# The last two experts of a mixture stage: summed in PSUM by one-hot products in place of a scatter to memory

## The diff under test

The last two of the 16 experts of a stage (`SPREAD`) are no longer scattered. X is loaded back once the first 14 scatters have landed and the buffers under X are read; each tile of X is put into two banks of PSUM by a product with the identity, and the last two experts' rows are added there by a product with a one-hot matrix (`pick_s`, `pick_p`, built by comparing token numbers with the experts' indices). LayerNorm's statistics and normalisation read PSUM. The last down product of a stage goes to banks 0 and 1 and waits for the hidden rows alone. Transposes use three banks instead of six, and the gate rows for the SSD layer move behind the dt products.

```diff
+        def turn_bank(b, t, h):
+
+            if b % 2 == 0:
+                return (4, 5, 0)[(2 * t + h) % 3]
+            return {1: ((4, 5), (2, 3), (0, 1)), 3: ((4, 5), (6, 7), (2, 3))}[b][t % 3][h]
+
+        def sum_banks(t):
+
+            return ((2, 3), (6, 7))[t % 2]
+
+        def down_bank(E):
+
+            return 6 if E % EXPERTS < EXPERTS - 1 else 0
...
+            def x_reload(L):
+
+                if L >= 0:
+                    sp.wait_ge(s["scattered"], 16 * SCATTERED * (L + 1))
+                    last = [n for n in range(ENTRIES) if n % NE in (IN_X, IN_X + 1)][-1]
+                    sp.wait_ge(s["ent_done"], ENTRIES * L + last + 1)
                 for t in range(NT):
                     sp.dma_start(X[:, t, :], z_rows[t * P:(t + 1) * P, :]).then_inc(x_back[t], 16)
...
+                if b % 2 == 0:
+                    if t == 1:
+                        pe.wait_ge(s["out_ready"], out_count(EXPERTS * (b // 2)))
+                    if t >= 1:
+                        pe.wait_ge(s["turn_a"], 4 * n)
+                    if t >= 2:
+                        pe.wait_ge(s["turn_v"], 4 * (n - 1))
+                elif t >= 3:
...
                 pe.wait_ge(s["hidT_ready"], 12 * (E + 1))
-                if E:
-                    pe.wait_ge(s["out_ready"], 5 * E)
+                b0 = down_bank(E)
+                if b0 == 0:
+                    pe.wait_ge(s["hid_ready"], 2 * (E + 1))
+                elif E:
+                    pe.wait_ge(s["out_ready"], out_count(E))
...
+            def sum_x(L, t):
+
+                b = 2 * L + 2
+                pe.wait_ge(x_back[t], 16 * (b - 1))
+                if t == 0:
+                    pe.wait_ge(s["hid_ready"], 2 * EXPERTS * (L + 1))
+                if t == 1:
+                    pe.wait_ge(s["out_ready"], out_count(EXPERTS * (L + 1) - 1))
+                if t >= 2:
+                    pe.wait_ge(s["ln_normed"], turn_n(b, t - 2) + 1)
+                for h in range(2):
+                    pe.matmul(bank[sum_banks(t)[h]][:, :], ident, X[:, t, h * 512:(h + 1) * 512], start=True, stop=False)
+
+            def sum_out(L, t):
+
+                if t == 0:
+                    pe.wait_ge(s["picks_ready"], 2 * (L + 1))
+                done = out_count(EXPERTS * (L + 1) - 1)
+                for h in range(2):
+                    n = slice(h * 512, (h + 1) * 512)
+                    out = bank[sum_banks(t)[h]][:, :]
+                    if t < NS:
+                        pe.wait_ge(s["out_ready"], done + (1 if h == 0 else 4))
+                        ins = pe.matmul(out, pick_s[:, t * P:(t + 1) * P], out_s[:, n], start=False, stop=True)
+                    else:
+                        pe.wait_ge(s["out_ready"], done + OUT_LAST)
+                        ins = pe.matmul(out, pick_p[0:48, :], out_p[0:48, n], start=False, stop=True)
+                ins.then_inc(s["route_mm"], 1)
...
                 down(EXPERTS * (L + 1) - 1)
+                sum_x(L, 0)
+                sum_x(L, 1)
+                sum_out(L, 0)
+                sum_out(L, 1)
...
-            pe.wait_ge(s["hid_ready"], 2 * EXPERTS)
-            gates(2, 0)
...
-            pe.wait_ge(s["gate_ready"], 12)
-            pe.wait_ge(s["scattered"], 16 * EXPERTS)
-            keep_busy(2, 4)
+            turn(2, 0)
+            sum_x(0, 2)
+            sum_out(0, 2)
             pe.wait_ge(s["ssdp_loaded"], 32)
-            turn(2, 0)
             for t in range(1, NT):
                 turn(2, t)
+                if t + 2 < NT:
+                    sum_x(0, t + 2)
+                    sum_out(0, t + 2)
                 dt_part(t - 1)
             dt_part(NT - 1)
+            gates(2, 4)
...
             for t in range(NT):
                 turn(2 * DEPTH, t)
+                if t + 2 < NT:
+                    sum_x(1, t + 2)
+                    sum_out(1, t + 2)
...
-                A((xn if b == 1 else X)[:, t, :], X[:, t, :], ACT.Identity, bias=nmean[:, 1, t:t + 1], scale=r)\
-                    .then_inc(s["ln_normed"], 1)
+                if b % 2:
+                    for h in range(2):
+                        ins = A((xn if b == 1 else X)[:, t, h * 512:(h + 1) * 512], bank[sum_banks(t)[h]][:, :], ACT.Identity,
+                                bias=nmean[:, 1, t:t + 1], scale=r)
+                        if h == 0:
+                            step(ins)
+                    step.sync()
...
+            def picks(L):
+
+                E, ps = EXPERTS - SPREAD, slice(CAP_S, SLOTS)
+                step(V.memset(small[:, 0, 0:2], -1.0))
+                step.sync()
+                for i in range(SPREAD):
+                    step(V.tensor_copy(slot_s[CAP_S * i:CAP_S * (i + 1), :], slot_i[0:CAP_S, E + i:E + i + 1]))
+                    step(V.tensor_scalar(slot_p[32 * i:32 * i + CAP_P, :], slot_i[ps, E + i:E + i + 1],
+                                         -float(SAMPLE), None, ALU.add))
+                step.sync()
+                dve.wait_ge(s["cst_loaded"], 16 * (L + 2))
+                last = [n for n in range(ENTRIES) if n % NE == NE - 1][-1]
+                dve.wait_ge(s["ent_done"], ENTRIES * L + last + 1)
+                V.tensor_scalar(pick_s, token, slot_s, None, ALU.is_equal).then_inc(s["picks_ready"], 1)
+                V.tensor_scalar(pick_p, token[:, 0:P], slot_p, None, ALU.is_equal).then_inc(s["picks_ready"], 1)
+
+            def last_evac(E):
+
+                dve.wait_ge(s["ent_done"], entry("d", E, KC // 2 - 1) + 1)
+                i, b0, ps = E % EXPERTS - SCATTERED, down_bank(E), slice(CAP_S, SLOTS)
+                if i == 0:
+                    step(V.memset(out_p[0:48, :], 0.0))
+                    step.sync()
+                o, q = CAP_S * i, slice(32 * i, 32 * i + CAP_P)
+                so = slice(o, o + CAP_S)
+                hi = slice(96, 96 + CAP_P)
+                V.tensor_tensor(out_s[so, 0:512], bank[b0][0:CAP_S, :], g80[0:CAP_S, 0:512], ALU.mult).then_inc(s["out_ready"], 1)
+                V.tensor_tensor(out_s[so, 512:768], bank[b0 + 1][0:CAP_S, 0:256], g80[0:CAP_S, 512:768], ALU.mult)\
+                 .then_inc(s["out_ready"], 1)
+                for j in range(2):
+                    V.tensor_tensor(out_s[o + 32 * j:o + 32 * j + 32, 768:D], bank[b0][96:128, 256 * j:256 * j + 256],
+                                    gq[96:128, 0:256], ALU.mult).then_inc(s["out_ready"], 1)
+                V.tensor_tensor(out_p[q, 0:512], bank[b0][ps, :], g80[ps, 0:512], ALU.mult).then_inc(s["out_ready"], 1)
+                V.tensor_tensor(out_p[q, 512:768], bank[b0 + 1][ps, 0:256], g80[ps, 512:768], ALU.mult).then_inc(s["out_ready"], 1)
+                V.tensor_tensor(out_p[q, 768:D], bank[b0 + 1][hi, 0:256], gq[hi, 256:512], ALU.mult).then_inc(s["out_ready"], 1)
...
             def turned_stats(b, t):
 
-                dve.wait_ge(x_back[t], 16 * b)
+                dve.wait_ge(s["route_mm"], 10 * (b // 2) + 6 + t)
                 ln_stats(b, t)
 
-            wx_rest(0, 0)
-            wx_rest(0, 1)
             turned_stats(1, 0)
             turned_stats(1, 1)
             for t in range(2, NT):
                 turned_stats(1, t)
                 turn_evac(2, t - 2)
+                if t > 2:
+                    wx_rest(0, t - 3)
```

More of the change, by code:

```diff
@@ L76, in entry, with out_count, scatter_count @@
     return ENTRIES * (E // EXPERTS) + STREAM.index((kind, E % EXPERTS, k))
+SPREAD = 2
+SCATTERED = EXPERTS - SPREAD
+OUT_OPS, OUT_LAST = 5, 7
+def out_count(E):
+    L, e = E // EXPERTS, E % EXPERTS
+    return L * (OUT_OPS * SCATTERED + OUT_LAST * SPREAD) + OUT_OPS * min(e, SCATTERED) + OUT_LAST * max(0, e - SCATTERED)
+def scatter_count(E):
+    return SCATTERED * (E // EXPERTS) + min(E % EXPERTS, SCATTERED)
 def entry_landed(n):
@@ L138, in sync, with build @@
         self.eng.wait_ge(self.sem, self.off + self.n - but)
-def build(nc, w_stream, w_moe, x_in, params, consts, router, w_dt, ln_rows, pw2_b, ssd_rows, state_in, y_out, state_out,
+def build(nc, w_stream, w_moe, x_in, params, consts, tokens, router, w_dt, ln_rows, pw2_b, ssd_rows, state_in, y_out, state_out,
           h_rows, z_rows):
@@ L228, in build @@
         xg = [take("moe", D) for _ in range(2)]
+        xin_at = at["moe"]
         xin = [take("moe", KC, COL96) for _ in range(2)]
@@ L248, in build @@
         out_sb = [hT_flat[:, i * D:(i + 1) * D] for i in range(2)]
+        ln_row = ln_gb[:, :, :].rearrange("p a b -> p (a b)")
+        out_s = ln_row[:, 0:D]
+        pick_s = ln_row[:, D:D + SAMPLE]
+        pick_p = ln_row[:, D + SAMPLE:D + SAMPLE + P]
+        out_p = scr[:, xin_at + KC * COL96 + 256:xin_at + KC * COL96 + 256 + D]
+        token = work[:, 0:SAMPLE]
+        slot_s, slot_p = small[:, 0, 0:1], small[:, 0, 1:2]
         g80 = gate_bc[:, 0, :]
@@ L489, in _ @@
             sp.wait_ge(o_added[1], 16 * 7)
-            x_reload()
+            x_reload(-1)
             sp.wait_ge(s["out_mm"], 2 * NT * GROUPS)
```

(55 more changed lines are left out.)

60 lines of the change are left out of this document (25 added, 35 removed).

## The computation

```python
def ec_moe(h, router_w, w_gate, w_up, w_down):
    T = h.shape[0]
    cap = EC_CAPACITY_FACTOR * T // N_EXPERTS
    aff = jax.nn.softmax((h @ router_w).astype(jnp.float32), axis=-1)
    gates, idx = lax.top_k(aff.T, cap)
    xin = h[idx]
    hid = jax.nn.silu(jnp.einsum("ecd,edf->ecf", xin, w_gate)) * jnp.einsum("ecd,edf->ecf", xin, w_up)
    out = jnp.einsum("ecf,efd->ecd", hid, w_down) * gates[..., None].astype(h.dtype)
    return jnp.zeros_like(h).at[idx.reshape(-1)].add(out.reshape(-1, h.shape[-1]))
...
        fp = ec_moe(hp.reshape(-1, D_MODEL), *moe_p).reshape(yp.shape)
        fs = ec_moe(hs.reshape(-1, D_MODEL), *moe_p).reshape(ys.shape)
        yp = layer_norm(ALPHA * yp + g_fp * fp, ln_ffn_g[i], ln_ffn_b[i])
        ys = layer_norm(ALPHA * ys + g_fs * fs, ln_ffn_g[i], ln_ffn_b[i])
```

## Where the time went without the edit

| | |
|---|---|
| median of three runs | 2147.84 us |
| span of the profiled execution | 2140.4 us |
| TensorE busy | 1995.6 us (93%) |
| VectorE busy | 1317.6 us (62%) |
| ScalarE busy | 484.7 us (23%) |
| chain that ended last | TensorE 76%, VectorE 11%, DMA 6%, ScalarE 4% |
| one of the 128x512 float32 products of L552 | 602 ns mean |
| weights of one expert buffer, issue to landing | about 24 us for 1 MB |

### Its profile

The page is one execution under the profiler, slowest core; times in us unless marked ns, Lnnn a source line. Parts: engine busy times, 40 slices in busy tenths (PEclk is TensorE's granted clock), DMA queues, the critical chain, the costliest instruction groups (busy, mean ns, idle before and its releaser), DMA issues.

```text
span 2140.4 us, 37393 instructions
## 1 busy us (share of the span) xinstructions
PE 1995.6 (93%) x16084; PEld 1265.4 (59%) x16084; DVE 1317.6 (62%) x2388; ACT 484.7 (23%) x1107; POOL 212.4 (10%) x176
## 2 busy tenths in 40 slices
PE   8999689799999999888999999999969999999994
PEld 5555367345555445578797797796743465554443
DVE  1999986354564455366785684776955446545634
ACT  3122253100000000155354255235330000000002
POOL 1000002200000000100201101111050000000000
PEclk9999889899999999979999999999979999999997
DMA  8346905999999999921024123231299999999995
GB/s 351 138 197 245 383 0 219 355 405 394 401 401 396 392 404 395 365 98 70 30 101 107 59 70 79 94 79 35 79 391 406 392 394 407 394 392 399 400 400 175
DMA packets 85557, 561.56 MB, mean 262 GB/s; under 512 B 9360, under 2 KB 14496, under 8 KB 29456
## 3 DMA queue, kind: packets, MB, share of 16 engines
q1 hardware_dynamic: 71456, 508.88, 59.4%
q0 software_dynamic: 12496, 45.05, 8.4%
q10 hardware_dynamic: 1440, 5.24, 0.6%
HBM read 522.96 MB, written 36.18 MB: 261 GB/s over the span
## 4 chain that ended last, share of the span: by engine, by line
PE 76%; DVE 11%; DMA 6%; ACT 4%; issue 2%; POOL 1%; SPq 0%; ACTq 0%; DVEq 0%; POOLq 0%
PE bank L750 19%; PE bank L752 11%; DVE scr L1801 7%; PE bank L778 5%; PE bank L782 5%; PE bank L906 3%; PE bank L785 3%; PE bank L907 3%; PE bank L909 3%; ACT scr L1553 2%; PE bank L788 2%; PE bank L1129 2%; PE bank L1124 2%; PE bank L1125 2%; PE bank L1081 1%
## 5 line engine op out<-in xcount | busy, mean ns | idle before, releaser
L1872 DVE STREAM_TRANSPOSE scr<-scr 32x256 f32<-32x256 f32 x360 | 156.6, 435 | 353.3 <-DMA scr<-h_rows,slot_i 342.9
L750 PE MATMUL bank<-scr 128*16 128x512 f32 (+1 forms) x1872 | 271.5, 592 | 0.3 <-DMA scr<-w_moe 0.3
L752 PE MATMUL bank<-scr 128*32 128x512 f32 (+1 forms) x624 | 271.2, 592 | 0.0
L750 PE MATMUL bank<-ring,scr 128*32 128x512 f32 (+1 forms) x1656 | 246.1, 602 | 1.5 <-DVE scr L1979 1.2
L752 PE MATMUL bank<-ring,scr 128*32 128x512 f32 x552 | 245.7, 602 | 0.0
L1313 ACT ACTIVATE tmp<-bank 80x512 f32<-80x512 f32 x64 | 34.4, 588 | 922.4 <-PE bank L752 922.4
L1801 DVE SCALAR_TENSOR_TENSOR scr<-scr,par 128x640 f32<-128x640 f32 x240 | 196.8, 878 | 4.6 <-ACT scr L1256 2.3
L1872 DVE STREAM_TRANSPOSE scr<-tmp 32x256 f32<-32x256 f32 x384 | 167.1, 435 | 12.2
L778 PE MATMUL bank<-scr 128*32 128x512 f32 (+1 forms) x816 | 141.5, 596 | 5.1 <-DVE hT L1920 5.1
L782 PE MATMUL bank<-scr 128*32 128x256 f32 x544 | 140.7, 381 | 0.0
L1606 POOL DMA_INDIRECT z_rows<-hT,slot_i x32 | 47.6, 1488 | 932.1 <-DVE hT L1920 932.1
(11 more groups left out here) (342 smaller groups left out, 4290.7 us busy)
## 6 DMA issues: line engine op xcount, KB each, us to landing
scr<-w_moe SPq DMA_DIRECT2D x172, 1024.0 KB, 24.4
ring<-w_moe SPq DMA_DIRECT2D x132, 1024.0 KB, 23.7
ring<-w_stream SPq DMA_DIRECT2D x38, 2048.0 KB, 10.3
X<-w_moe SPq DMA_DIRECT2D x40, 1024.0 KB, 24.4
hT<-w_moe SPq DMA_DIRECT2D x20, 1024.0 KB, 24.5
ln_gb<-w_moe SPq DMA_DIRECT2D x20, 1024.0 KB, 24.3
ring<-w_stream SPq DMA_DIRECT2D x11, 1024.0 KB, 5.2
X<-z_rows SPq DMA_DIRECT2D x15, 512.0 KB, 6.1
```

The source lines that it names most:

```text
L750: pe.matmul(bank[b0 + i][g:g + m, :], xin[E % 2][:, k, g:g + m], w[:, i * 512:(i + 1) * 512], start=(k == 0), stop=(k == KC - 1))
L752: ins = pe.matmul(bank[b0 + i][96:96 + n, :], xin[E % 2][:, k, o:o + n], w[:, 3 * 512:4 * 512], start=(k == 0), stop=(k == KC - 1))
L1872: V.transpose(dst[q:q + 32, :, o:o + 32], src[o:o + 32, :].rearrange("p (k c) -> p k c", c=P)[:, :, q:q + 32]).then_inc(done, 1)
```

## Expected

Weights stream through the experts; where the change acts, a serial chain binds. Statistics 19 and 10 us earlier, less about 11 and 4 to 6 us given back, leave 8 and 5 us: 13 us, or 2135 us, range 2124 to 2144.

## Measured

New time over old: 1.0040, so close to no change.

The changed kernel took 2154.2 us (median of seven runs, 2151.05 to 2158.35); the kernel before took 2147.32 us in the runs taken beside it. The ratio is 1.0040, with a 95% interval of 1.0028 to 1.0052: slower by about 0.4%.

A forecast was written before the change was run, and what follows sets the result against it.

The forecast's parts named there:

- a gain of 8 us in the first stage and 5 us in the second: After each stage's experts: what earlier statistics leave after the loop's give-back, 13 us together, or 2135 us.
- Statistics start 19 us earlier in the first stage, 10 in the second.: First LayerNorm statistics after the experts: near 902 instead of 921.29, and near 2108 instead of 2118.02.
- a second step: Before the first statistics: products of about 0.6 us lie under seven eviction operations (3.5 us against 2.4) for the first tile.
- The loop gives back 11 and 5 us.: LayerNorm loop of transpose, sum, statistics, normalisation: gives back about 11 us in the first stage, 4 to 6 in the second.
- The waits for banks: LayerNorm loop: with three banks for transposes, a transpose waits until ScalarE has emptied the tile before; no size of its own.
- What else came into the first stage: First-stage loop: router-like dt products and two weight splits of VectorE, counted within the about 11 us given back.
- The last down product no longer waits 2.53 us for its banks.: First stage's last down product: its 2.53 us wait for the eviction of the expert before it is removed.
- The other side, 2152 us: Both stages lose more than they save: low-clock loop on every tile, X's reload delaying last weights; no separate chance given.

## Afterwards

### Why the prediction was wrong

The main cause: LayerNorm after each mixture stage became a loop in which TensorE's summing products, its transposes, VectorE's statistics and ScalarE's normalisation wait for each other, tile by tile. From the first statistics on it takes 14.7 us longer in the first stage (26.7 to 41.4) and 10.9 us longer in the second (22.4 to 33.2), while statistics start only 11.5 and 8.5 us earlier, so 5.5 us are lost there. With the products of the second stage cut to an eighth, that stage, from the last silu to the end, fell from 59.85 to 54.1 us (57.5 before the change), and the kernel was back at the time of before (ratio 0.9999, 0.9988 to 1.0010), helped by 4.0 us ahead of that stage which the edit does not touch; with four banks for its transposes as well, the stage took 50.6 us. In the first stage, doubling the identity products lengthened two steps of the loop by 1.71 and 1.72 us, their full length.

The forecast was a gain of 8 us in the first stage and 5 us in the second; measured were losses of 3.2 and 2.4 us. Of some 18.5 us between, 7.5 and 1.5 us are statistics that started later than forecast, and 3.7 and 5.9 us are a loop that gave back more.

Point by point:

- **"Statistics start 19 us earlier in the first stage, 10 in the second."** Wrong in the first by a misread row. The chain of waits shows statistics at 921.29, but that is the third tile, which the chain passes through; the first tile's are at 915.40, so 5.9 us of the 19 were never there; the chain left the first tile's out because they ended nothing. Measured: 11.5 and 8.5 us. The other 1.5 us or so in each stage belong to a second step that failed: the products were said to lie under VectorE's evictions for the first tile, and the first statistics waited 1.70 and 1.90 us for them.
- **"The loop gives back 11 and 5 us."** The mechanism was named rightly and mis-sized: 14.7 and 10.9 us. Most of it, 9.7 and 9.2 us, lies between the normalisations of the second and the last tile, where three steps took 9.44, 4.31 and 6.24 us instead of 3.99, 3.15 and 3.15 in the first stage, and 8.18, 4.31 and 5.94 us instead of 3.08 each in the second. The products were priced too low. Their price was taken from the page's 602 ns for a 128x512 float32 product, but that row counts records: a float32 product leaves two of them, the timeline's x4 stand for two products in the source, and at the full clock two products take 1.72 us from start to start. So the four of a tile take 3.4 us at the full clock (1.72 for the two of each kind), and 4.1 to 5.3 us for the third tile, part of it at the low clock; the prediction had some 3 us at the low clock, where two products took 3.41 us in the first stage and four would take 6.8 us, an estimate from that. Nor was TensorE mostly idle there: in the first stage of the kernel before it was busy for 29.6 of the 41.1 us up to the projection. The Trainium skill, "FP8 and Floating Point Precision", section "TensorE Precision Notes", says that true float32 goes through the array in four passes. If each pass takes one clock a column, 4 x 512 columns at 2.4 GHz are 0.85 us, an estimate from that page's four passes; the trace agrees with 0.86 us a product.
- **The waits for banks** (a transpose waits until ScalarE has emptied the tile before) were named but given no price of their own. Four banks instead of three took 2.6 us off the second stage, and 4.1 us with short products.
- **What else came into the first stage** was put down to dt products and two weight splits of VectorE. Two other things came in: ScalarE's splits, which wait for a weight transfer until 907.63, and some 4.8 us of gate products ahead of the projection, once done while TensorE waited for the scatter. With both moved out of it, the stretch from the first statistics to the projection was 5.2 us shorter; the kernel took 2151.5 us, and the moved gate products cost 3.7 us farther on.
- **"The last down product no longer waits 2.53 us for its banks."** This step held: done alone on the kernel before, it gave 2139.63 us, a ratio of 0.9973, with 3.4 us won in the second stage and 0.8 us in the first. The whole change against that run is 1.0040/0.9973 = 1.0067, some 14 us; that is what the rest of the change costs together (sums in PSUM, three banks for transposes, moved gate products), by two ratios and not by a run that adds the rest alone.
- **The other side, 2152 us** (the loop runs at the low clock on every tile and X's reload holds up the last weights), was near the measured 2154.2, and in part for its first reason: the loop, but not at the low clock on every tile, as the second to fourth tile's transposes took 1.04 to 1.09 us in both stages. Its second reason shows little as said: TensorE's longest wait for the last experts' weights (1.05 us, at 2050.35) falls ahead of the reload's issue (2083.05), and behind the issue it waits 0.6 and 0.4 us ahead of the last down products, where the first stage waits 0.56 us without the early reload too. What the reload does hold up is the next layer's first weights: they are issued 12.8 us later than before, and ScalarE, which splits them first, normalises the first stage's first tile 2.3 us late.

What stays open: in the first stage the 9.5 us that remain without the moved work were not divided by leaving products out, since the next layer would have got other data; by the trace of that run 8.7 us of them lie in the same three steps between normalisations. The last 3.3 us of the second stage, with short products and four banks, are placed by the trace and not by a run: 2.7 us lie between the normalisations of the second and the third tile, where the third tile's sum waits its turn behind the first tile's transposes, and the steps behind are 0.2 us longer each, about as much as normalisation in two halves out of PSUM takes more (1.45 us a tile against 1.24).

### What to carry to other kernels

A wait that is taken off a serial stretch is worth what the stretch behind it leaves of it: when the removed transfer let all tiles arrive together and the new way makes each tile pass through a shared engine, add up one tile's whole round (product, statistics, normalisation, transpose) and compare that period with the old one, not the first tile's start. Take the start of a stretch from an engine's timeline, since a chain of waits shows only the tiles that ended last, and check how many records one product of the source leaves before using a mean. When a change has several parts, try each alone: here one part gained 0.27% and the rest lost more than that. And look at what a transfer that moves forward in a queue now stands in front of.

### What the runs showed of the hardware

TensorE's granted clock can pay back a part of added work. With two more products a tile, the stretch from the first tile's transposes to the second's ran at a granted clock of 1.00 (2.4 GHz) and took 6.09 us; without them it took 7.06 us in the changed kernel, at 0.62, and 5.9 to 7.3 us in three other traces of the same first stage. The gate products behind the loop took 3.8 instead of 5.1 to 5.6 us. This is one trace against four, so the size is not settled. The reverse was seen too: with products cut to an eighth, each tile's eight transposes took 1.94 to 1.97 us, at a granted clock of 0.50 (1.2 GHz), where the second to fourth tile's had taken 1.04 to 1.09 us between full-length products; with four banks as well, two of the five were back at 1.09 us.
